# RoPE in a fused decoder block: the rotated half by a permutation matmul instead of duplicated projection columns

## The chip, the cores and the metric

One Trainium2 chip; the kernel runs on all 8 cores, each with its own 4 of the 32 sequences (8192 tokens). The metric is device time of the slowest core in microseconds. The program has two parts: a preparation that scales and casts the weights to bf16 and builds diagonal matrices for the convolutions, all stored to DRAM, and then 16 tiles of 512 tokens.

## The reference

```
h = rms_norm(x, ln_mix_pre)
conv_in, q, k, v, g_conv, g_attn = split(h @ w_in)      # 2048, 1024, 128, 128, 1024, 1024
u = conv_in[:, :1024] * sigmoid(conv_in[:, 1024:])
u = silu(layer_norm(depthwise_conv31(u)))               # -> y_conv = u @ w_conv_out
q, k = apply_rope(q), apply_rope(k)                     # 16 and 2 heads of 64
y_attn = sliding_window_sink_attention(q, k, v) @ w_attn_out   # window 128
x = x + rms_norm((sig(g_conv) * y_conv + sig(g_attn) * y_attn) @ w_out)
h = rms_norm(x); up = depthwise_conv3(h @ w_up)         # 2 x 2816
x = x + rms_norm((silu(gate) * val) @ w_down)

def apply_rope(x, cos, sin):
    x1, x2 = split(x, 2, axis=-1)
    return concatenate([x1 * cos - x2 * sin, x2 * cos + x1 * sin])
```

Within a head of 64 the rope is x * cos + rot(x) * (signed sin), where rot swaps the two halves of 32 and the sign sits in the sine table.

## The kernel before, in words

Activations are kept transposed (channels on the 128 partitions, 512 tokens in the free dimension). The order of the work on each engine is the order in which the Python program lists the operations: a small scheduler (`Prog`) keeps one list for each engine, in program order, and adds semaphore waits from keys read and written (`ps0` to `ps7` are PSUM banks, `rt0`, `sig0`, `usq0` and so on are regions of one SBUF arena; regions that overlap conflict). ScalarE, VectorE and GpSimd also wait for their own earlier results. Nothing is reordered. Most matmuls have line 334 (`MM`), ScalarE's operations 305 and 306 (`ACT`), VectorE's 312 and 313 (`TS`), 317 (`STT`), 321 (`TT`), 324 (`CP`); a tile's name is mostly `arena`.

Preparation (lines 394 to 452): `build_diags` writes 13 groups of up to 31 scaled 128x128 identities (VectorE) and stores them; `prep` loads a weight in pieces of 128 rows by up to 2048 columns (SP queue), converts each on ScalarE or VectorE in turn, and stores it in bf16 (ScalarE's queue). Two staging slots alternate for both. The order is the diagonals, then w_in, the two output projections, w_up, w_down. The layout of w_in, 6528 columns, is made by the host: it holds the 1024 q columns and 128 k columns twice, the second time with the halves of each head swapped.

Each tile goes through `phase_A1` (conv projections and gate), `rope_tables`, `phase_B` (31-tap convolution as matmuls with diagonals, and the sums for the layer norm in banks 5 and 6), `ln_head` (its mean and reciprocal deviation: VectorE, with Square and Sqrt on ScalarE), `phase_A2`, `phase_C` (attention), `phase_D` (output projections, merge, norm) and `phase_E` (feed-forward). Projections go chunk by chunk: 8 matmuls of 128x512 into the next of four rotating banks (`proj_chunk`, `next_bank`).

The change is in `phase_A2` (line 541). For c = 0 to 7 it projects q (bank bq) and its rotated copy (bank br), takes bq * cos and br * sin on VectorE, and adds them on GpSimd; then `ln_apply(c)` (line 611) normalizes chunk c of the convolution branch: two VectorE operations and a Silu on ScalarE. The same is done for k, without ln_apply, then 32 small matmuls for V, and 16 gate chunks, each with a Tanh on ScalarE.

Of the kernel before, what the change touches and what calls it, by code (L numbers as in the profile page):

```python
# [6 lines left out]
F32 = mybir.dt.float32  # L7
BF16 = mybir.dt.bfloat16
I32 = mybir.dt.int32
AF = mybir.ActivationFunctionType  # L10
ALU = mybir.AluOpType
# [163 lines left out]
O_G1, O_G3, O_BG, O_CW, O_CB, O_LG, O_LB, O_FW, O_FB, O_IF, O_SG = 0, 8, 16, 32, 280, 288, 296, 304, 436, 480, 481  # L175
# [4 lines left out]
def build_program():  # L180
    nc = bass.Bass("TRN2", target_bir_lowering=False)
    x_d = nc.dram_tensor("x", [8192, 1024], F32, kind="ExternalInput").ap()
    pos_d = nc.dram_tensor("pos", [4, 2048], I32, kind="ExternalInput").ap()
    win_d = nc.dram_tensor("w_in_p", [1024, 6528], F32, kind="ExternalInput").ap()
    wb_d = nc.dram_tensor("w_b_p", [1024, 2048], F32, kind="ExternalInput").ap()
    wout_d = nc.dram_tensor("w_out", [1024, 1024], F32, kind="ExternalInput").ap()
    wup_d = nc.dram_tensor("w_up_p", [1024, 5632], F32, kind="ExternalInput").ap()
# [1 line left out]
    prm_d = nc.dram_tensor("prm", [128, NPRM], F32, kind="ExternalInput").ap()  # L189
    rowp_d = nc.dram_tensor("rowp", [1, NROW], F32, kind="ExternalInput").ap()  # L190
    y_d = nc.dram_tensor("y", [8192, 1024], F32, kind="ExternalOutput").ap()
    wA = nc.dram_tensor("wA", [13, 128, 8, 512], BF16).ap()
    wB = nc.dram_tensor("wB", [4, 128, 8, 512], BF16).ap()
    wC = nc.dram_tensor("wC", [2, 128, 8, 512], BF16).ap()
    wD = nc.dram_tensor("wD", [11, 128, 8, 512], BF16).ap()
# [8 lines left out]
    wring = sb("wring", [128, NWSLOT, 8, 512], BF16)  # L204
    wflat = wring.rearrange("p s k t -> p s (k t)")
    hTm = sb("hTm", [128, 4, 1024], BF16)
    hTa = sb("hTa", [128, 8, 512], BF16)
# [8 lines left out]
    ident = sb("ident", [128, 128], BF16)  # L216
# [8 lines left out]
    ps = nc.alloc_psum_tensor("ps", [128, 8, 512], F32).ap()  # L225

    def sub(off, n):
        return arena[:, off:off + n]
# [3 lines left out]
    usq = sub(8432, 1024).rearrange("p (c t) -> p c t", c=2)  # L232
# [5 lines left out]
    attnT = sub(27888, 4096).rearrange("p (c t) -> p c t", c=8)  # L238
    mergedT = sub(31984, 4096).rearrange("p (c t) -> p c t", c=8)
    diag = sub(36080, 4096).rearrange("p (s k t) -> p s k t", s=2, k=16)  # L240
    posi = sub(40176, 1024).bitcast(I32)
    cosT = sub(41200, 1024).bitcast(F32)
    sinT = sub(42224, 1024).bitcast(F32)
    rt = [sub(43248, 1024).bitcast(F32), sub(44272, 1024).bitcast(F32)]
# [13 lines left out]
    R = P.region  # L258
# [30 lines left out]
        R("raw%d" % n, 33792 + n * 516 + 2, 33792 + (n + 1) * 516)  # L289
    R("fx0", 39440, 40464)  # L290
    R("fx1", 40464, 41488)
    R("posi", 40176, 41200)
    R("cosT", 41200, 42224)
    R("sinT", 42224, 43248)
# [25 lines left out]
    def TT(eng, out, in0, in1, op, reads, writes):  # L320
        return P.op(eng, lambda e: e.tensor_tensor(out=out, in0=in0, in1=in1, op=op), reads, writes)  # L321
# [33 lines left out]
    def wload(src):  # L355
        slot = wctr[0] % NWSLOT
        wctr[0] += 1
        w = src.shape[-1]
        DMA("sp", wring[:, slot, :, 0:w], src, (), ["wr%d" % slot])
        return slot  # L360
# [33 lines left out]
    def prep(src, dst, KC, C, gain_off):  # L394
        for kc in range(KC):
            c0 = 0
            while c0 < C:
                cw = min(2048, C - c0)
                slot = pc[0] % 2
                DMA("sp", stin[:, slot, 0:cw], src[kc * 128:(kc + 1) * 128, c0:c0 + cw], (), ["stin%d" % slot])  # L400
                eng = "act" if pc[0] % 2 == 0 else "dve"
                o_ap = stout[:, slot, 0:cw]
                i_ap = stin[:, slot, 0:cw]
                rd = ["stin%d" % slot, "prm"]
                wr = ["stout%d" % slot]
                if gain_off is None:
                    if eng == "act":
                        ACT(o_ap, i_ap, AF.Copy, rd, wr)
                    else:
                        CP("dve", o_ap, i_ap, rd, wr)  # L410
                else:
                    g = pcol(gain_off, kc)
                    if eng == "act":
                        ACT(o_ap, i_ap, AF.Identity, rd, wr, scale=g)
                    else:
                        TS("dve", o_ap, i_ap, g, None, ALU.mult, None, rd, wr)
                u0 = c0 // 512
                w = min(512, cw)
                nu = cw // w
                d_ap = dst[u0:u0 + nu, :, kc, 0:w].rearrange("u p c -> p u c")  # L420
                s_ap = stout[:, slot, 0:cw].rearrange("p (u c) -> p u c", u=nu)
                stores.append(DMA("act", d_ap, s_ap, ["stout%d" % slot], ()))
                pc[0] += 1
                c0 += cw
# [3 lines left out]
    def build_diags(dst, cols):  # L428
        slot = pc[0] % 2
        pc[0] += 1  # L430

        def fn(e):
            ins = None
            for m, col in enumerate(cols):
                ins = e.tensor_scalar(out=stbf[:, slot, m, :], in0=ident, scalar1=prm[:, col:col + 1],  # L435
                                      scalar2=None, op0=ALU.mult)
            return ins
        P.op("dve", fn, ["ident", "prm"], ["stin%d" % slot])
        n = len(cols)
        stores.append(DMA("act", dst[:, 0:n * 128], stbf[:, slot, 0:n, :].rearrange("p m t -> p (m t)"),  # L440
                          ["stin%d" % slot], ()))

    for c in range(8):
        build_diags(wF[c], [O_CW + c * 31 + k for k in range(31)])
    for u in range(5):
        chs = range(10 * u, min(44, 10 * u + 10))
        build_diags(wG[u], [O_FW + ch * 3 + k for ch in chs for k in range(3)])
    prep(win_d, wA, 8, 6528, O_G1)
    prep(wb_d, wB, 8, 2048, None)
    prep(wout_d, wC, 8, 1024, None)  # L450
    prep(wup_d, wD, 8, 5632, O_G3)
    prep(wdn_d, wE, 22, 1024, None)

# [60 lines left out]
    def proj_chunk(slot, j, which="a"):  # L514
        b = next_bank()
        hT = hTa if which == "a" else hTb
        MM(ps[:, b, :], [(wring[:, slot, kc, j * 128:(j + 1) * 128], hT[:, kc, :]) for kc in range(8)],
           ["wr%d" % slot] + (HTA if which == "a" else HTB), ["ps%d" % b])
        return b
# [19 lines left out]
                    ["ps%d" % bv, "sig%d" % sl], ["uT%d" % c])  # L539

    def phase_A2(i):
        for u in range(4):
            slot = wload(wA[4 + u])
            for half in range(2):
                c = 2 * u + half
                bq = proj_chunk(slot, 2 * half)
                br = proj_chunk(slot, 2 * half + 1)
                if c % 2 == 0:
                    r0, r1, k0, k1 = rt[0], rt[1], "rt0", "rt1"
                else:  # L550
                    r0, r1, k0, k1 = sig[:, 0, :], sig[:, 1, :], "sig0", "sig1"
                TT("dve", r0, ps[:, bq, :], cosT, ALU.mult, ["ps%d" % bq, "cosT"], [k0])
                TT("dve", r1, ps[:, br, :], sinT, ALU.mult, ["ps%d" % br, "sinT"], [k1])
                TT("pool", qT[:, c, :], r0, r1, ALU.add, [k0, k1], ["qT%d" % c])
                ln_apply(c)
        slot = wload(wA[12][:, :, 0:384])
        bq = proj_chunk(slot, 0)
        br = proj_chunk(slot, 1)
        TT("dve", rt[0], ps[:, bq, :], cosT, ALU.mult, ["ps%d" % bq, "cosT"], ["rt0"])
        TT("dve", rt[1], ps[:, br, :], sinT, ALU.mult, ["ps%d" % br, "sinT"], ["rt1"])  # L560
        TT("pool", kT[0][0:64, 128:640], rt[0][0:64, :], rt[1][0:64, :], ALU.add, ["rt0", "rt1"], ["kT"])
        TT("pool", kT[1][64:128, 128:640], rt[0][64:128, :], rt[1][64:128, :], ALU.add, ["rt0", "rt1"], ["kT"])
        for s in range(4):
            MM(ps[:, 7, s * 128:(s + 1) * 128],
               [(hTa[:, kc, s * 128:(s + 1) * 128], wring[:, slot, kc, 256:384]) for kc in range(8)],
               ["wr%d" % slot] + HTA, ["ps7"])
        ACT(V[:, 1:5, :, 0:64], ps[:, 7, :].rearrange("p (s g d) -> p s g d", s=4, g=2), AF.Copy, ["ps7"], ["V"])
        for u in range(4):
            slot = wload(wA[8 + u])
            for j in range(4):  # L570
                cc = 4 * u + j
                b = proj_chunk(slot, j)
                dst = gcT[:, cc, :] if cc < 8 else gaT[:, cc - 8, :]
                ACT(dst, ps[:, b, :], AF.Tanh, ["ps%d" % b, "hb"], ["g%d" % cc], scale=0.5, bias=hb[:, cc:cc + 1])
# [260 lines left out]
def _host_layout(inputs):  # L835
    f = np.float32
    w_in = np.asarray(inputs["w_in"], f)[0]
    cols = []
    for c in range(8):
        cols += list(range(c * 128, (c + 1) * 128)) + list(range(1024 + c * 128, 1024 + (c + 1) * 128))  # L840
    d = np.arange(64)
    rot = (d + 32) % 64
    for c in range(8):
        for perm in (d, rot):
            for h in (c, 8 + c):
                cols += list(2048 + h * 64 + perm)
    cols += list(range(3328, 5376))
    for perm in (d, rot):
        for g in range(2):
            cols += list(3072 + g * 64 + perm)  # L850
    cols += list(range(3200, 3328))
    w_in_p = np.ascontiguousarray(w_in[:, np.array(cols)])
    wco = np.asarray(inputs["w_conv_out"], f)[0]
# [56 lines left out]
```

How the kernel before makes its waits and increments, by code:

```python
            def run(e, eng):  # L125
                for r in self.ops[e]:
                    for e2, i2 in r["waits"].items():
                        eng.wait_ge(csem[e2], self.ops[e2][i2]["cval"])
                    dw = {}
                    for (e2, i2) in r["dma_waits"]:
                        q, s, v = dma_sem_val(e2, i2)
                        dw[(q, s)] = max(dw.get((q, s), 0), v)
                    for (q, s), v in dw.items():
                        eng.wait_ge(dsem[q][s], v)
                    if r["fn"] is None:
                        continue
                    if r["dma"]:
                        j = r["dma_j"]
                        if j >= N:
                            eng.wait_ge(dsem[e][j % N], 16 * (j // N))
                    ins = r["fn"](eng)
                    if r["dma"]:
                        ins.then_inc(dsem[e][r["dma_j"] % N], 16)
                    elif r["signal"]:
                        ins.then_inc(csem[e], 1)
                if e == "sp":
                    dw = {}
                    for (e2, i2) in final_waits:
                        q, s, v = dma_sem_val(e2, i2)
                        dw[(q, s)] = max(dw.get((q, s), 0), v)
                    for (q, s), v in dw.items():
                        eng.wait_ge(dsem[q][s], v)
```

## Time and profile before

| what | value |
|---|---|
| timed runs | 7252.22, 7660.71, 7786.34 us (median 7660.71) |
| profiled execution | 6971.3 us |
| span of its slowest core (first to last instruction) | 6969.8 us |
| spans of the eight cores | 6955.2 to 6969.8 us |
| mean granted TensorE clock | 0.963 to 0.965 of 2.4 GHz |
| first tile's start on TensorE | 535.6 us after the span's start |
| DMA moved | 992 MB in the span |

Read it so: the profiled execution is the one whose rows stand below; it was shorter than each of the three timed runs. Busy shares are of the span; the first twelfth of the span is the preparation, in which TensorE has no work. A busy TensorE counts the modelled length of overlapping matmuls (0.38 us each), while in a dense stretch a new one starts every 0.22 us.

### The profile page before, as it was taken

What the parts mean: (1) busy time and instruction counts of PE and PEld (TensorE: products, weight loads), DVE (VectorE), ACT (ScalarE), POOL (GpSimd) and SP (SyncE); (2) the same over time, 40 slices, a digit from 0 to 9 for tenths busy, and PEclk for the clock granted to TensorE, in tenths of its full rate; (3) what the DMA queues carried; (4) which work ended last, traced back from release to release, by engine and by line L of the source; (5) the groups of instructions that cost most, each with busy time, mean ns of one, the idle gap of its engine ahead of it and who ended that gap; (6) DMA issues with size and microseconds to landing.
All of it is one profiled execution on the core that took longest, in us unless ns stands there. A gap on an engine that the chain in (4) does not pass through costs nothing.

```text
span 6969.8 us, 90774 instructions; the slowest of 8 cores (6955.2 to 6969.8 us)
## 1 busy us (share of the span) xinstructions
PE 5805.7 (83%) x28720; PEld 2674.3 (38%) x29280; DVE 2044.0 (29%) x4677; ACT 2073.5 (30%) x3410; POOL 759.4 (11%) x2025
## 2 busy tenths in 40 slices
PE   0008898998989898998989899898989989898998
PEld 0004343444434344444434344343434444343443
DVE  4112323232332323232332423233242322323232
ACT  0112323233332323333232333323233232323233
POOL 0000101011010101101110101101010110101011
PEclk9999999999999999999999999999999999999999
DMA  6874434333343433334333333433343333434333
GB/s 213 259 243 157 147 122 148 123 131 140 129 157 117 153 118 121 148 119 167 120 141 129 140 130 113 167 126 153 117 152 112 137 143 132 154 112 158 116 113 119
DMA packets 192001, 992.48 MB, mean 142 GB/s; under 512 B 16304, under 2 KB 70192, under 8 KB 121776
## 3 DMA queue, kind: packets, MB, share of 16 engines
q1 hardware_dynamic: 142592, 903.66, 36.3%
q10 hardware_dynamic: 48944, 82.98, 3.2%
q8 instruction: 248, 4.06, 0.2%
q14 instruction: 217, 1.78, 0.1%
HBM read 903.60 MB, written 82.97 MB: 142 GB/s over the span
## 4 chain that ended last, share of the span: by engine, by line
PE 74%; DVE 9%; DMA 6%; issue 5%; ACT 4%; POOL 1%; DVEq 0%; ACTq 0%; POOLq 0%; SPq 0%
PE ps L334 73%; ACT junk L305 2%; DMA wA<-arena 2%; DVE arena L666 2%; ACT arena L306 2%; DMA wD<-arena 2%; DVE xbuf L317 1%; DVE arena L321 1%; PE ps L342 1%; DVE arena L435 1%; DVE ps L608 1%; DMA wE<-arena 1%; DVE arena L312 1%; POOL st L321 1%; DVE arena L317 1%
## 5 line engine op out<-in xcount | busy, mean ns | idle before, releaser
L334 PE MATMUL ps<-hTa,wring 128*128 128x512 bf16 x6256 | 1405.3, 383 | 50.2 <-DVE arena L321 40.9
L334 PE MATMUL ps<-hTb,wring 128*128 128x512 bf16 x5534 | 1367.7, 389 | 29.9 <-DVE hTb L324 23.8
L334 PE MATMUL ps<-arena,wring 128*128 128x512 bf16 x5888 | 1335.6, 384 | 40.1 <-DVE arena L324 25.3
L306 ACT ACTIVATE arena<-ps 128x512 bf16<-128x512 f32 (+1 forms) x1392 | 812.7, 619 | 1534.3 <-PE ps L334 1362.0
L334 PE MATMUL ps<-arena 128*128 128x512 bf16 x4802 | 1175.1, 381 | 70.1 <-POOL arena L324 30.3
L334 PEld LDWEIGHTS ps<-hTa,wring 128*128 128x128 bf16 x6400 | 628.6, 99 | 814.2 <-issue 86.1
L334 PEld LDWEIGHTS ps<-arena,wring 128*128 128x128 bf16 x6016 | 591.9, 99 | 767.6 <-issue 77.1
L334 PEld LDWEIGHTS ps<-hTb,wring 128*128 128x128 bf16 x5632 | 557.9, 100 | 713.9 <-issue 96.6
L342 PE MATMUL ps<-ident,hTm 128*128 128x128 bf16 x1024 | 98.5, 254 | 764.9 <-DVE hTm L312 752.8
L334 PEld LDWEIGHTS ps<-arena 128*128 128x128 bf16 x4928 | 479.8, 98 | 659.4 <-issue 90.7
L317 DVE SCALAR_TENSOR_TENSOR arena<-ps,prm_sb,arena 128x512 bf16<-128x512 f32 x352 | 264.2, 750 | 1356.1 <-ACT arena L306 941.9
L321 POOL TENSOR_TENSOR arena<-arena 128x512 bf16<-128x512 f32 x256 | 324.7, 1268 | 2546.9 <-DVE arena L321 1312.6
L306 ACT ACTIVATE arena<-ps,prm_sb 128x512 f32<-128x512 f32 (+1 forms) x608 | 403.4, 685 | 639.3 <-PE ps L334 620.3
L305 ACT ACTIVATE junk<-ps 128x512 bf16<-128x512 f32 x256 | 152.8, 597 | 1110.6 <-PE ps L334 1094.4
L317 DVE SCALAR_TENSOR_TENSOR arena<-arena,ps 128x512 f32<-128x512 bf16 (+1 forms) x384 | 264.0, 687 | 640.7 <-PE ps L334 322.3
L342 PEld LDWEIGHTS ps<-ident,hTm 128*128 128x128 bf16 x1024 | 79.6, 114 | 796.8 <-issue 782.7
L306 ACT ACTIVATE arena<-arena,prm_sb 128x512 bf16<-128x512 f32 (+3 forms) x172 | 158.9, 924 | 671.3 <-DVE arena L321 252.1
L321 POOL TENSOR_TENSOR st<-st,mhalf 128x1 f32<-128x1 f32 x256 | 158.9, 621 | 1638.9 <-DVE st L313 1638.9
L321 DVE TENSOR_TENSOR arena<-ps,rowp_sb 128x512 f32<-128x512 f32 x256 | 176.9, 691 | 532.4 <-ACT junk L305 527.3
L324 POOL COPY rawhalo<-arena 128x2 bf16<-128x2 bf16 x704 | 129.7, 184 | 1563.5 <-ACT arena L306 1558.7
L334 PE MATMUL ps<-wring,arena 128*128 128x512 bf16 x1008 | 227.0, 381 | 54.3 <-POOL arena L321 42.1
L306 ACT ACTIVATE arena<-ps,hb 128x512 bf16<-128x512 f32 x256 | 175.9, 687 | 267.2 <-PE ps L334 267.2
(66 smaller groups left out, 2983.3 us busy)
## 6 DMA issues: line engine op xcount, KB each, us to landing
wring<-wA SPq DMA_DIRECT2D x192, 1024.0 KB, 5.0
wring<-wD SPq DMA_DIRECT2D x176, 1024.0 KB, 7.9
wring<-wF SPq DMA_DIRECT2D x128, 992.0 KB, 5.2
arena<-wE SPq DMA_DIRECT2D x32, 2816.0 KB, 20.1
wring<-wB SPq DMA_DIRECT2D x64, 1024.0 KB, 4.8
arena<-wG SPq DMA_DIRECT2D x64, 960.0 KB, 6.2
xbuf<-x SPq DMA_DIRECT2D x16, 2048.0 KB, 11.0
wring<-wC SPq DMA_DIRECT2D x32, 1024.0 KB, 6.2
```

The lines of the kernel that those rows point to most:

```text
L305: return e.activation(out=out, in_=in_, func=func, scale=scale, bias=bias, accum_out=accum)
L306: return e.activation(out=out, in_=in_, func=func, scale=scale, bias=bias)
L312: return e.tensor_scalar(out=out, in0=in0, scalar1=s1, scalar2=None, op0=op0)
L317: return P.op("dve", lambda e: e.scalar_tensor_tensor(out=out, in0=in0, scalar=scalar, in1=in1, op0=op0, op1=op1), reads, writes)
L321: return P.op(eng, lambda e: e.tensor_tensor(out=out, in0=in0, in1=in1, op=op), reads, writes)
L324: return P.op(eng, lambda e: e.tensor_copy(out=out, in_=in_), reads, writes)
L334: ins = e.matmul(out, lhsT=l, rhs=r, start=(start and i == 0), stop=(stop and i == n - 1))
L342: ins = e.transpose(out=o, in_=i_, identity=ident)
L435: ins = e.tensor_scalar(out=stbf[:, slot, m, :], in0=ident, scalar1=prm[:, col:col + 1], scalar2=None, op0=ALU.mult)
L608: P.op("dve", lambda e: e.reciprocal(out=ps[:, 5, :], in_=var), ["tB0"], ["ps5"])
L666: ins = e.tensor_scalar(out=attn_tm[:, asl, h * 64:(h + 1) * 64], in0=o3[:, cc, 0:64], scalar1=st[:, 16 + 4 * bank2 + cc:17 + 4 * bank2 + cc],
```

## The change

w_in keeps one copy of each q and k column (5376 columns, 11 blocks of 512 instead of 13; q takes 2 blocks of 4 chunks). At the start of `phase_A2` VectorE builds Rm, a 128x128 matrix that swaps the halves of each head, from four column blocks of the identity. For each chunk of q and for k ScalarE copies the projection from PSUM to SBUF (bf16, regions usq0 and usq1), one matmul with Rm writes its rotation to the next bank, and the products with cos and sin follow as before. Pieces of the preparation that are wider than 512 columns are cut to a multiple of 512. The diagonals of the 31-tap convolution are built behind w_in, those of the 3-tap one behind the output projections.

```diff
-    win_d = nc.dram_tensor("w_in_p", [1024, 6528], F32, kind="ExternalInput").ap()
+    win_d = nc.dram_tensor("w_in_p", [1024, 5376], F32, kind="ExternalInput").ap()
-    wA = nc.dram_tensor("wA", [13, 128, 8, 512], BF16).ap()
+    wA = nc.dram_tensor("wA", [11, 128, 8, 512], BF16).ap()
...
+    Rm = sub(36080, 128)
...
                 cw = min(2048, C - c0)
+                if cw > 512 and cw % 512:
+                    cw = (cw // 512) * 512
...
+    prep(win_d, wA, 8, 5376, O_G1)
     for c in range(8):
         build_diags(wF[c], [O_CW + c * 31 + k for k in range(31)])
+    prep(wb_d, wB, 8, 2048, None)
+    prep(wout_d, wC, 8, 1024, None)
     for u in range(5):
...
-    prep(win_d, wA, 8, 6528, O_G1)
-    prep(wb_d, wB, 8, 2048, None)
-    prep(wout_d, wC, 8, 1024, None)
...
     def phase_A2(i):
-        for u in range(4):
+        for (d0, s0) in ((0, 32), (32, 0), (64, 96), (96, 64)):
+            CP("dve", Rm[:, d0:d0 + 32], ident[:, s0:s0 + 32], ["ident"], ["Rm"])
+
+        def rope_chunk(bq, sl, r0, r1, k0, k1):
+            ACT(usq[:, sl, :], ps[:, bq, :], AF.Copy, ["ps%d" % bq], ["usq%d" % sl])
+            br = next_bank()
+            MM(ps[:, br, :], [(Rm, usq[:, sl, :])], ["Rm", "usq%d" % sl], ["ps%d" % br])
+            TT("dve", r0, ps[:, bq, :], cosT, ALU.mult, ["ps%d" % bq, "cosT"], [k0])
+            TT("dve", r1, ps[:, br, :], sinT, ALU.mult, ["ps%d" % br, "sinT"], [k1])
+
+        for u in range(2):
             slot = wload(wA[4 + u])
-            for half in range(2):
-                c = 2 * u + half
-                bq = proj_chunk(slot, 2 * half)
-                br = proj_chunk(slot, 2 * half + 1)
+            for j in range(4):
+                c = 4 * u + j
+                bq = proj_chunk(slot, j)
...
-                TT("dve", r0, ps[:, bq, :], cosT, ALU.mult, ["ps%d" % bq, "cosT"], [k0])
-                TT("dve", r1, ps[:, br, :], sinT, ALU.mult, ["ps%d" % br, "sinT"], [k1])
+                rope_chunk(bq, c % 2, r0, r1, k0, k1)
                 TT("pool", qT[:, c, :], r0, r1, ALU.add, [k0, k1], ["qT%d" % c])
                 ln_apply(c)
-        slot = wload(wA[12][:, :, 0:384])
+        slot = wload(wA[10][:, :, 0:256])
         bq = proj_chunk(slot, 0)
-        br = proj_chunk(slot, 1)
...
+        rope_chunk(bq, 0, rt[0], rt[1], "rt0", "rt1")
```

## Rows read from the trace of the kernel before

**Rows 1.** The page: span, busy times of the engines, chain that ended last by engine.
```profile
span 6969.8 us, 90774 instructions; the slowest of 8 cores (6955.2 to 6969.8 us)
...
PE 5805.7 (83%) x28720; PEld 2674.3 (38%) x29280; DVE 2044.0 (29%) x4677; ACT 2073.5 (30%) x3410; POOL 759.4 (11%) x2025
...
PE 74%; DVE 9%; DMA 6%; issue 5%; ACT 4%; POOL 1%; DVEq 0%; ACTq 0%; POOLq 0%; SPq 0%
```

**Rows 2.** Timeline of TensorE, first tile: start us, us, what, count, idle before it.
```profile
631.79 0.38 PE L334 MATMUL ps<-arena,ones 128*128 128x512 bf16 x1 [0.20 <-ACT arena L306]
632.00 7.07 PE L334 MATMUL ps<-hTa,wring 128*128 128x512 bf16 x31
641.62 26.02 PE L334 MATMUL ps<-hTa,wring 128*128 128x512 bf16 x110 [2.55 <-DVE arena L321]
667.48 1.95 PE L334 MATMUL ps<-wring,hTa 128*128 128x128 bf16 x32
```

**Rows 3.** The same in the ninth tile.
```profile
3845.20 7.07 PE L334 MATMUL ps<-hTa,wring 128*128 128x512 bf16 x31
...
3878.98 1.95 PE L334 MATMUL ps<-wring,hTa 128*128 128x128 bf16 x32
```

**Rows 4.** Timeline of VectorE, first tile, from the reciprocal of ln_head on.
```profile
636.61 3.36 DVE L608 RECIPROCAL ps<-arena 128x512 f32<-128x512 f32 x1 [2.10 <-ACT arena L306]
640.08 0.70 DVE L317 SCALAR_TENSOR_TENSOR ps<-arena,ps 128x512 f32<-128x512 f32 x1
640.68 1.28 DVE L321 TENSOR_TENSOR arena<-ps,arena 128x512 f32<-128x512 f32 x2
641.88 1.47 DVE L321 TENSOR_TENSOR arena<-arena,ps 128x512 f32<-128x512 bf16 x2
643.26 1.28 DVE L321 TENSOR_TENSOR arena<-ps,arena 128x512 f32<-128x512 f32 x2
```

**Rows 5.** Timeline of ScalarE, first tile: end of phase_B, Sqrt, first Silu, V copy.
```profile
630.38 1.26 ACT L306 ACTIVATE arena<-ps,prm_sb 128x512 bf16<-128x512 f32 x2 [5.87 <-PE ps L334]
...
643.42 1.28 ACT L306 ACT_TABLE_LOAD   x1 [6.92 <-DVE arena L321]
644.72 0.81 ACT L306 ACTIVATE arena<-arena,prm_sb 128x512 bf16<-128x512 f32 x1
...
669.52 0.60 ACT L306 ACTIVATE V<-ps 128x512 bf16<-128x512 f32 x1 [2.13 <-PE ps L334]
671.25 0.69 ACT L306 ACTIVATE arena<-ps,hb 128x512 bf16<-128x512 f32 x1 [1.13 <-PE ps L334]
```

**Rows 6.** Instructions by line and shape: busy us, mean ns, idle before, releasers.
```profile
L306 ACT ACTIVATE arena<-ps 128x512 bf16<-128x512 f32 x1200 | 674.1, 600 | 1048.1 <-PE ps L334 1046.3 <-remote 1.1
...
L324 DVE CAST arena<-arena 128x512 int32<-128x512 f32 x32 | 13.7, 427 | 3.3
...
L327 DVE MEMSET mhalf<- 128x8 f32 x1 | 0.1, 65 | 0.0
```

**Rows 7.** Timeline of VectorE in attention: two small operations, the second needs the first.
```profile
700.71 0.16 DVE L321 TENSOR_TENSOR st<-ps,esink 128x4 f32<-128x4 f32 x1 [32.27 <-PE ps L334]
700.98 0.18 DVE L660 RECIPROCAL st<-st 128x4 f32<-128x4 f32 x1
```

**Rows 8.** Stretches: length, busy PE, PEld, DVE, ACT, POOL, granted clock, DMA share, GB/s.
```profile
642.00:644.00 2.00, 2.00 (x6) 0.69 (x5) 1.90 (x4) 0.58 (x1) 1.27 (x1) 0.50 0.82 277
...
767.00:774.00 7.00, 4.31 (x25) 1.96 (x24) 4.43 (x9) 3.00 (x8) 1.47 (x2) 1.00 0.00 0
```

**Rows 9.** Preparation of w_in: VectorE's conversions, then DMA issues with us to landing.
```profile
218.30 1.29 DVE L312 TENSOR_SCALAR arena<-arena,prm_sb 128x2048 bf16<-128x2048 f32 x1 [8.43 <-DMA wA<-arena]
229.31 1.28 DVE L312 TENSOR_SCALAR arena<-arena,prm_sb 128x2048 bf16<-128x2048 f32 x1 [9.72 <-DMA wA<-arena]
238.46 1.28 DVE L312 TENSOR_SCALAR arena<-arena,prm_sb 128x2048 bf16<-128x2048 f32 x1 [7.87 <-DMA wA<-arena]
...
arena<-w_in_p SPq DMA_DIRECT2D x24, 1024.0 KB, 6.8
...
wC<-arena ACTq DMA_DIRECT2D x8, 256.0 KB, 5.9
```

More of the change, by code:

```diff
@@ L291, in build_program @@
     R("fx1", 40464, 41488)
+    R("Rm", 36080, 36208)
     R("posi", 40176, 41200)
@@ L551, in phase_A2 @@
                     r0, r1, k0, k1 = sig[:, 0, :], sig[:, 1, :], "sig0", "sig1"
-                TT("dve", r0, ps[:, bq, :], cosT, ALU.mult, ["ps%d" % bq, "cosT"], [k0])
-                TT("dve", r1, ps[:, br, :], sinT, ALU.mult, ["ps%d" % br, "sinT"], [k1])
+                rope_chunk(bq, c % 2, r0, r1, k0, k1)
                 TT("pool", qT[:, c, :], r0, r1, ALU.add, [k0, k1], ["qT%d" % c])
                 ln_apply(c)
-        slot = wload(wA[12][:, :, 0:384])
+        slot = wload(wA[10][:, :, 0:256])
         bq = proj_chunk(slot, 0)
-        br = proj_chunk(slot, 1)
-        TT("dve", rt[0], ps[:, bq, :], cosT, ALU.mult, ["ps%d" % bq, "cosT"], ["rt0"])
-        TT("dve", rt[1], ps[:, br, :], sinT, ALU.mult, ["ps%d" % br, "sinT"], ["rt1"])
+        rope_chunk(bq, 0, rt[0], rt[1], "rt0", "rt1")
         TT("pool", kT[0][0:64, 128:640], rt[0][0:64, :], rt[1][0:64, :], ALU.add, ["rt0", "rt1"], ["kT"])
@@ L564, in phase_A2 @@
             MM(ps[:, 7, s * 128:(s + 1) * 128],
-               [(hTa[:, kc, s * 128:(s + 1) * 128], wring[:, slot, kc, 256:384]) for kc in range(8)],
+               [(hTa[:, kc, s * 128:(s + 1) * 128], wring[:, slot, kc, 128:256]) for kc in range(8)],
                ["wr%d" % slot] + HTA, ["ps7"])
@@ L568, in phase_A2 @@
         for u in range(4):
-            slot = wload(wA[8 + u])
+            slot = wload(wA[6 + u])
             for j in range(4):
@@ L841, in _host_layout @@
     d = np.arange(64)
-    rot = (d + 32) % 64
     for c in range(8):
-        for perm in (d, rot):
-            for h in (c, 8 + c):
-                cols += list(2048 + h * 64 + perm)
+        for h in (c, 8 + c):
+            cols += list(2048 + h * 64 + d)
     cols += list(range(3328, 5376))
-    for perm in (d, rot):
-        for g in range(2):
-            cols += list(3072 + g * 64 + perm)
+    cols += list(range(3072, 3200))
     cols += list(range(3200, 3328))
```

## The prediction

> **What bounds the kernel now.** I began with the page: TensorE is busy for 83% of the span and carries 74% of the chain that ended last [rows 1]. So a change that takes matmuls away looks like a gain, and the question is whether the place it takes them from is paced by TensorE, and still would be. I therefore read the timeline of the stretch that the change rewrites, engine by engine, in the first and in the ninth of 16 tiles.
>
> TensorE enters phase A2 at 632.00, runs 32 projection matmuls (four chunks: q and its rotated copy for c = 0 and 1), stops at about 639.1, resumes at 641.62 and reaches the V matmuls at 667.48 [rows 2]. That is 35.5 us for 144 matmuls; in the ninth tile 33.8 [rows 3]. Twelve tiles are like the first and four like the ninth: mean 35.1. One matmul is issued every 0.216 us (31 from 632.00, and 144 x 0.216 = 31.1), one q step (16 matmuls) takes 3.46.
>
> The stop is the layer norm's tail on VectorE. The reciprocal of 512 columns holds it for 3.36 us, one more operation follows at 640.08, and only then do the rope products start, at 640.68 [rows 4]. Until then all four rotating PSUM banks are full. In a saturated stretch one q step costs VectorE 2.58 us (640.68 to 643.26): two rope products, then the two operations of ln_apply [rows 4]. Below 3.46, so the q loop is paced by TensorE now. ScalarE has one Silu of 0.81 us in each step [rows 5]; nothing waits for it.
>
> **The change part by part.**
>
> *Removed:* per tile 8 x 8 + 8 = 72 matmuls of the rotated columns. *Added:* 9 matmuls with Rm. By matmul count alone: 63 x 0.216 = 13.6 us a tile, 218 us in all. I don't book this, because of what the new steps wait for.
>
> *The new chain.* In the changed q step ScalarE copies the projection to SBUF, TensorE multiplies it by Rm, VectorE forms r1 from the result, then ln_apply's two operations, then ScalarE's Silu. The next step's copy stands on ScalarE's queue behind this Silu, and TensorE's queue holds the next rotation behind that copy. So each step closes a loop through three engines, and steps can't overlap. Its terms:
> - copy 0.60 [rows 6]; from the end of an activation to the matmul that waits for it 0.15 (630.38 + 1.26 to 631.79) [rows 5, 2];
> - rotation matmul 0.38 [rows 2]; from its end to VectorE 0.11, an estimate between the 0.15 just read and the 0.07 below;
> - r1, then ln_apply: 2.07, from 641.28 (r1 starts half way through the pair 640.68 to 641.88) to 643.35; from there to ScalarE 0.07 (643.42) [rows 4, 5];
> - Silu 0.81, of which some 0.10 overlaps the next instruction, as back-to-back pairs do: 0.70.
>
> The sum is 4.08 us a step against 3.46. With both hand-overs to and from TensorE at nothing it is 3.8; either way above 3.46. The next projection (8 x 0.216 = 1.73) lies inside the wait, and so does r0.
>
> *The start.* Before, four chunks hide under the layer norm's tail; now one does (1.73 us), since TensorE's next instruction is rotation 0. It waits for Rm, whose four copies stand on VectorE behind the whole layer norm head, from 640.7 (8.7 after the start). A copy of 32 columns isn't in the trace: it lies between 0.065 (8 columns) and 0.43 (512 columns) [rows 6]; dependent small operations start 0.27 apart [rows 7]. I take 0.25 each, 1.0 in all (bounds 0.3 and 1.7). Rotation 0 then starts at 9.8, r1 at 10.3, ln_apply ends at 12.4, the table load before the first Silu (1.28, it is not covered before either) and the Silu bring the copy of step 1 to 14.5, and rotation 1 to 15.25. The copy needs no table load of its own: the V copy stands between Silu and Tanh without one [rows 5]; if it did, it would add 2.56 a step, the upper bound.
>
> *The end.* From rotation 1 seven more steps (c = 2 to 7 and k) of 4.08 lead to rotation k at 43.8, and V starts at 44.0. Against 35.1 that is 8.9 us later in each tile. V, gates and all that follows hang on the same queue, and nothing later catches up: the gates are TensorE's 128 matmuls without a gap.
>
> *The clock.* A stop of 2.5 us is followed by a stretch at granted 0.50, the 1.2 GHz level [rows 8]; the 7.8 us stop of the new start will be too. Rotation 0 and projection 1 then take 3.84 instead of 1.95, which still fits into the wait. After that TensorE is busy 1.95 of 4.08, 48%. A stretch with 62% busy kept the full clock [rows 8]. I take it that the clock comes back within two or three steps, and charge 1.1 us a tile (bounds 0 and 6). Together 10.0 a tile, 160 in all.
>
> *The preparation.* One row block of w_in takes 20.2 us (218.30 to 238.46), of which 11.0 lie between the third piece's conversion and that of the next block's first (218.30 to 229.31) [rows 9]. Its pieces go from 2048, 2048, 2048, 384 to 2048, 2048, 1024, 256 columns: the same count, and the last two shrink. The third's store of 256 KB then lands in 5.9 us, and what is left in the 11.0 is the next block's first load, 6.8 behind a conversion of 1.3 [rows 9], some 8.5: 2.5 less. By columns it would be 1152/6528 of 20.2, 3.5 less. I take 3.0 for each of 8 blocks, 24 in all (bounds 10 and 28). The new order of the diagonal builds adds one more start-up of the load stream (some 8 us) and hides another behind the setup: +4 (bounds -8 and +12). Sum -20. Loads of weights in the tiles fall from 13 to 11 per tile in the projections; they are off the path, worth 0.
>
> **Sum.** The profiled execution took 6971.3 (span 6969.8). 6971 + 160 - 20 = 7111, or 2.0% more.
>
> The three timed runs took 7252 to 7786 with median 7660.7, 689 us above the profiled one; no trace shows where. If the excess lies in the 74% of the span that TensorE paces, a matmul takes 13% longer, 0.245. Then the old section is 32 x 0.245 hidden by the tail, a start again at 9.6, and 112 x 0.245 = 27.4: 37.0. The new one is hardly longer than before (the loop has one matmul in it): 44.0. The difference is 7.0 + 1.1 = 8.1 a tile, 130 in all, and the forecast 7661 + 130 - 20 = 7770, 1.4% more. A measurement of this kernel can tell about 2% from no change.
>
> **The rivals.**
>
> *1. The clock stays at 1.2 GHz in the whole q loop.* For it: the loop starts there, and 48% is under the 62% that kept it. Against it: at that level TensorE is busy 80% of a step, which looks dense. A step is then paced by nine matmuls and the copy: 3.84 + 0.16 + 0.11 + 0.60 + 0.15 = 4.86, 0.8 more, times seven: 5.5 a tile instead of 1.1. That adds 70: 7840 (7181 beside the profile).
>
> *2. The rotation hides, and the change pays.* It decides itself at one point: whether the copy of step c+1 gets past the Silu of step c. If it does, VectorE's 2.58 paces the loop: V at 9.8 + 8 x 2.58 = 30.4, and a tile saves 4.7 by the profile and 6.6 at the timed runs' pace: 7660 - 106 - 20 = 7535. If even the stop at the start hid, the full matmul price holds: 63 x 0.245 x 16 = 247, 7393. Against it: the order of both queues follows the order in which the program lists the operations, ln_apply(c) ahead of rope_chunk(c+1), and the Silu of step c starts 2.6 us after rotation c does (0.38 + 0.11 + 2.07 + 0.07), while projection c+1 is done after 2.1, so the copy is the one that is held.
>
> *3. Dense matmuls are what is slow in the timed runs.* If the 689 us lie in half of TensorE's time only, the dense half to which this section belongs, a matmul there takes 0.27: old section 9.6 + 112 x 0.27 = 39.8, new one 44.0, difference with the clock's share 5.3 a tile: 7661 + 85 - 20 = 7725, 0.8% more. The profile, at 0.216 in every dense stretch, doesn't show such a state. The Trainium skill describes it: TensorE: Matmul & The Clock Gate, Part 1, says that a peak-current limiter takes a die to 13/16 of the clock once three of its cores run dense matmuls. By that page a matmul would take 0.266; the trace of this case contradicts it for the profiled execution.
>
> **How the numbers follow.** Forecast 0.50, rival 1 0.20, rival 2 0.12, rival 3 0.18. The predicted time is the forecast's, 7770. The range must take in that the timed runs of one kernel lie 7% apart: from 7110 (the forecast at the profile's pace) to 7930 (the slowest timed run with the forecast's 1.4% and a little). Slower by over 2%: all of rival 1 and two fifths of the forecast, whose two readings lie at 1.4% and 2.0%: 0.40. Faster by over 2%: most of rival 2, 0.10. Within 2%: 0.50.
>
> **What would show it.** In the profile after: V starts some 44 us after the first matmul of A2 and not 35; TensorE's wait for ScalarE's arena copies grows by about 2 us for each of 8 steps a tile, some 250 us in all; a single stop of 7 to 8 us after the first eight matmuls; VectorE's r1 every 4.1 us; granted clock below 1.00 after the stop. The forecast is wrong if rotations follow each other at 3.4 us or less, if ScalarE loads a table at each copy, if Rm's copies take over 2 us, or if the first tile starts much earlier or later than 20 us before its present place.

## The result, and the profile after

The changed kernel is slower: 1.0234 of the kernel before, 95% interval 1.0216 to 1.0251. Its profiled stretch and those of before are compared on core 5, whose granted clock knows only 1.00 and 0.50 in both: span 7121.0 us against 6967.7, 153 us more. The median over all executions is 7338.2 us beside 7335.0 for the kernel before; in many of them, of either kernel, cores of one half of the chip ran at a lower granted clock for part of the time, which the ratio and the times named below leave out: without it the changed kernel took 7133 to 7144 us.

TensorE does less and waits more. The page of core 5, its busy times and the chain that ended last:

```profile
PE 5725.6 (80%) x28272; PEld 2588.9 (36%) x28272; DVE 2053.1 (29%) x4741; ACT 2156.5 (30%) x3554; POOL 758.9 (11%) x2025
...
PE 71%; DVE 11%; ACT 6%; issue 6%; DMA 5%; POOL 1%; DVEq 0%; ACTq 0%; POOLq 0%; SPq 0%
```

Before, TensorE was busy for 5840.2 us on this core and carried 76% of the chain, ScalarE 4%.

The waits of TensorE on core 5 (who waited for whom: us in total, times, longest):

```profile
PE ps L344 <- DVE hTm L314: 721.2, 50, 505.8
PE ps L336 <- ACT arena L308: 265.1, 231, 2.7
PE ps L336 <- DVE arena L326: 148.9, 27, 8.2
```

The longest of the first row is the preparation: the first tile now starts after 505.8 us. It was 536.4 on this core, so 30.6 us are won there. The second row held 56.1 us before; 209 us are new and stand for the copies (some 250 were forecast). The third held 25 us before; what is new is the stop at each tile's start, behind Rm's copies, while the wait for VectorE's tensor-by-tensor products, where the old stop stood, falls from 51.2 to 13.7 us.

Where the time went shows in the timeline of TensorE, core 5, second tile (start, length, what; in brackets the idle time before it):

```profile
1013.84 1.89 PE L336 MATMUL ps<-hTa,wring 128*128 128x512 bf16 x8
1023.59 0.58 PE L336 MATMUL ps<-arena 128*128 128x512 bf16 x1 [7.87 <-DVE arena L326]
1023.97 3.52 PE L336 MATMUL ps<-hTa,wring 128*128 128x512 bf16 x8
1029.18 0.38 PE L336 MATMUL ps<-arena 128*128 128x512 bf16 x1 [1.68 <-ACT arena L308]
1029.39 1.89 PE L336 MATMUL ps<-hTa,wring 128*128 128x512 bf16 x8
1033.42 0.38 PE L336 MATMUL ps<-arena 128*128 128x512 bf16 x1 [2.14 <-ACT arena L308]
...
1059.89 0.38 PE L336 MATMUL ps<-arena 128*128 128x512 bf16 x1 [2.06 <-ACT arena L308]
1060.11 1.95 PE L336 MATMUL ps<-wring,hTa 128*128 128x128 bf16 x32
```

One projection, a stop of 7.87 us, then rotation 0 (the single matmuls `ps<-arena` are the rotations), projection 1, a wait for ScalarE, rotation 1, and so on. V starts 46.3 us after A2 does; over the 16 tiles the mean is 46.6, against 34.9 on this core before [rows 2, 3]. That makes 11.7 us a tile, 187 in all. V and the gates take 0.5 us more a tile (8 in all): in five of the 16 tiles they start at granted 0.50, which before they never did. With the 30.6 of the preparation this gives 165. The missing 11 us are won outside A2, mostly between a tile's attention and the next tile's A2 (336.2 us for 336.8); which operation wins them is open.

ScalarE and VectorE in the same tile:

```profile
1027.73 0.82 ACT L308 ACTIVATE arena<-arena,prm_sb 128x512 bf16<-128x512 f32 x1
1028.45 0.58 ACT L308 ACTIVATE arena<-ps 128x512 bf16<-128x512 f32 x1
1031.97 0.81 ACT L308 ACTIVATE arena<-arena,prm_sb 128x512 bf16<-128x512 f32 x1 [2.94 <-DVE arena L323]
1032.70 0.58 ACT L308 ACTIVATE arena<-ps 128x512 bf16<-128x512 f32 x1
```

```profile
1022.44 1.00 DVE L326 COPY arena<-ident 128x32 bf16<-128x32 bf16 x4
...
1029.20 1.29 DVE L323 TENSOR_TENSOR arena<-ps,arena 128x512 f32<-128x512 f32 x2 [2.85 <-ACT arena L308]
1030.41 1.47 DVE L323 TENSOR_TENSOR arena<-arena,ps 128x512 f32<-128x512 bf16 x2
```

Read it as one loop: the Silu at 1027.73, the copy on its heels at 1028.45, rotation 1 at 1029.18, the products r0 and r1 from 1029.20, ln_apply from 1030.41 to 1031.88, the next Silu at 1031.97, the next copy at 1032.70, rotation 2 at 1033.42. The copy comes right behind the Silu, though the projection that it copies was ready before the Silu began (1029.39 + 1.89). It is so in seven of this tile's eight steps; in the other the projection ran at the lower clock and ended after the Silu.

### The profile page after: what moved, and what is told of

It reads as the page before. It is cut to its first block, busy times and chain, and to the rows that moved or that the text cites. A ratio compares the mean times of both kernels' runs of the same rounds, so it can differ in the third digit from the quotient of the medians.

```text
span 7425.2 us, 89842 instructions; the slowest of 8 cores (7115.7 to 7425.2 us)
## 1 busy us (share of the span) xinstructions
PE 6061.5 (82%) x28272; PEld 2674.8 (36%) x28272; DVE 2054.1 (28%) x4741; ACT 2162.0 (29%) x3554; POOL 758.8 (10%) x2025
## 4 chain that ended last, share of the span: by engine, by line
PE 72%; DVE 11%; issue 5%; ACT 5%; DMA 5%; POOL 1%; DVEq 0%; ACTq 0%; POOLq 0%; SPq 0%
PE ps L336 71%; DVE arena L323 3%; ACT arena L308 3%; DVE arena L676 2%; ACT junk L307 2%; DMA wD<-arena 1%; DMA wA<-arena 1%; DVE xbuf L319 1%; PE ps L344 1%; DVE arena L439 1%; DMA wE<-arena 1%; DVE ps L618 1%; POOL st L323 1%; DVE arena L319 1%; DMA wB<-arena 0%
## 5 line engine op out<-in xcount | busy, mean ns | idle before, releaser
L336 PE MATMUL ps<-arena 128*128 128x512 bf16 x5072 | 1324.5, 399 | 390.8 <-ACT arena L308 208.5
L336 PE MATMUL ps<-hTb,wring 128*128 128x512 bf16 x5632 | 1454.4, 406 | 17.7 <-DVE hTb L326 17.7
L336 PE MATMUL ps<-arena,wring 128*128 128x512 bf16 x6016 | 1424.4, 400 | 30.7 <-DVE arena L326 21.4
L308 ACT ACTIVATE arena<-ps 128x512 bf16<-128x512 f32 (+2 forms) x1536 | 901.7, 616 | 1656.6 <-PE ps L336 1497.3
L336 PE MATMUL ps<-hTa,wring 128*128 128x512 bf16 x5248 | 1333.0, 418 | 2.4 <-DVE hTa L326 1.2
L336 PEld LDWEIGHTS ps<-arena 128*128 128x128 bf16 x5072 | 510.2, 101 | 1132.7 <-issue 741.9
L336 PEld LDWEIGHTS ps<-arena,wring 128*128 128x128 bf16 x6016 | 609.6, 102 | 823.0 <-issue 305.3
L336 PEld LDWEIGHTS ps<-hTb,wring 128*128 128x128 bf16 x5632 | 575.1, 103 | 766.3 <-issue 339.5
L336 PEld LDWEIGHTS ps<-hTa,wring 128*128 128x128 bf16 x5248 | 546.8, 105 | 712.4 <-issue 338.5
L336 PE MATMUL ps<-wring,arena 128*128 128x512 bf16 x1024 | 246.7, 404 | 51.9 <-POOL arena L323 42.1
## 6 DMA issues: line engine op xcount, KB each, us to landing
arena<-wE SPq DMA_DIRECT2D x32, 2816.0 KB, 20.6
```

Source lines behind the costliest of these rows:

```text
L308: return e.activation(out=out, in_=in_, func=func, scale=scale, bias=bias)
L336: ins = e.matmul(out, lhsT=l, rhs=r, start=(start and i == 0), stop=(stop and i == n - 1))
```

## The experiments

The theory: the copy of step c+1 is held by the Silu of step c, which closes the loop. The rivals: the added operations cost what they cost in any order; the clock; the start alone; TensorE itself. "V at 37.0" below means that V starts 37.0 us after A2's first matmul, on average over the 16 tiles; in the changed kernel it is 46.6. The expectations name runs by label: e3_fill is run 3, e4_r0_first run 4, e6_rope_first run 7.

**1. The copy ahead of the Silu.** `proj_copy` is a projection with ScalarE's copy, `rope_tail` the rotation with r0 and r1.

```diff
-                bq = proj_chunk(slot, j)
...
-                rope_chunk(bq, c % 2, r0, r1, k0, k1)
-                TT("pool", qT[:, c, :], r0, r1, ALU.add, [k0, k1], ["qT%d" % c])
-                ln_apply(c)
...
+        bq = proj_copy(0)
+        for c in range(8):
...
+            rope_tail(bq, c % 2, r0, r1, k0, k1)
+            TT("pool", qT[:, c, :], r0, r1, ALU.add, [k0, k1], ["qT%d" % c])
+            bq = proj_copy(c + 1)
+            ln_apply(c)
```

> The changed kernel, but the projection and the copy of step c+1 are listed ahead of ln_apply(c), so that ScalarE's copy no longer stands behind the Silu of step c. Loop theory (the loss is that copy waiting for the Silu): a step falls from 4.4 us to 2.85 (rotation to the end of the next projection 2.1, copy 0.6, hand-over 0.15), V starts about 33 us after the start of A2 and not 46.5, some 13.5 us less in each of 16 tiles: 6900 us beside the 7121 to 7133 of the changed kernel, about 1% under the kernel before. Rival, fixed cost (a copy, a matmul and two hand-overs cost what they cost, in whatever order): within 20 us of the changed kernel. Rival, clock (the half-level stretches of the q loop are the loss): the granted clock has to rise to 1.00 and the step stays over 4 us.

Measured: 6973 and 6980 us; the kernel before took 6969 to 6987 beside it. V at 37.0 (core 1). TensorE, second tile:

```profile
1008.40 0.59 PE L336 MATMUL ps<-arena 128*128 128x512 bf16 x1 [7.94 <-DVE arena L326]
...
1013.10 0.38 PE L336 MATMUL ps<-arena 128*128 128x512 bf16 x1 [0.89 <-ACT arena L308]
1013.32 1.89 PE L336 MATMUL ps<-hTa,wring 128*128 128x512 bf16 x8
1016.15 0.38 PE L336 MATMUL ps<-arena 128*128 128x512 bf16 x1 [0.94 <-ACT arena L308]
```

The wait before a rotation falls from 2.14 to 0.9 us, the step at full clock from 4.24 to 3.05, the mean of steps 2 to 8 from 4.41 to 3.16. The same operations on the same engines, in another order, give back 9.6 us a tile: the fixed cost rival is out. But that only draws level with the kernel before, where 1% less was expected. I had set the step at 2.85 and forgotten the first, which runs at the lower clock and takes 4.70; the size is therefore 150 us and not 220.

**2. Rm built ahead of the layer norm.**

```diff
+        for (d0, s0) in ((0, 32), (32, 0), (64, 96), (96, 64)):
+            CP("dve", Rm[:, d0:d0 + 32], ident[:, s0:s0 + 32], ["ident"], ["Rm"])
         ln_head()
         phase_A2(i)
```

> The changed kernel, with Rm's four copies listed ahead of ln_head instead of behind it. Loop theory: only the start changes, rotation 0 no longer waits for Rm but for its copy, and r0 of step 0 starts 1.0 us earlier; V starts 1.0 us earlier in each tile, 16 us in all, steps unchanged at 4.4. If the stop at the start were mainly Rm's, the 7.9 us stop would go and 5 us or more a tile with it (80 us).

Measured: 7111 us, V at 45.5 (core 1), 1.1 us earlier, as expected. TensorE, second tile:

```profile
1023.43 0.38 PE L336 MATMUL ps<-arena 128*128 128x512 bf16 x1 [3.36 <-ACT arena L308]
1023.65 2.65 PE L336 MATMUL ps<-hTa,wring 128*128 128x512 bf16 x8
1032.35 0.59 PE L336 MATMUL ps<-arena 128*128 128x512 bf16 x1 [6.05 <-ACT arena L308]
```

The stop doesn't go, it is cut in two: rotation 0 runs early, and rotation 1 then waits for the first Silu, which stands behind the whole layer norm.

**3. Seven more matmuls behind each q projection.** TensorE then has 16 matmuls in a step instead of 9.

```diff
                 bq = proj_chunk(slot, j)
+                MM(ps[:, 4, :], [(ident, hTa[:, kc, :]) for kc in range(7)], ["ident"] + HTA, ["ps4"])
```

> The changed kernel, with 7 more matmuls (identity times an activation block, to a bank that A2 doesn't use) behind each of the 8 q projections; their result is not used. TensorE then does twice the work in the q loop. Loop theory: they fit into the 2.1 us in which it waits, so V starts no later, and as they keep the granted clock at 1.00 the step falls from 4.39 to about 4.25, V some 1 us earlier: 0 to 16 us less in all. Clock rival: more than 2 us a tile less, 30 us and more in all. If TensorE's own work paced the loop, 7 x 0.216 = 1.5 us a step would be added, 12 us a tile, 190 in all.

Measured: 7123 us, V at 45.5 (core 1), 1.1 us earlier and not 12 later. TensorE, second tile:

```profile
1035.73 0.38 PE L336 MATMUL ps<-arena 128*128 128x512 bf16 x1 [0.34 <-ACT arena L308]
1035.95 1.89 PE L336 MATMUL ps<-hTa,wring 128*128 128x512 bf16 x8
1037.67 1.67 PE L336 MATMUL ps<-hTa,ident 128*128 128x512 bf16 x7
1039.97 0.38 PE L336 MATMUL ps<-arena 128*128 128x512 bf16 x1 [0.62 <-ACT arena L308]
```

56 matmuls more in each tile cost nothing, the plainest sign that matmuls taken out of this loop win nothing. In the changed kernel an average of 20 of the 46.6 us up to V stand at granted 0.50 (core 5). Here it is 6.8, nearly all in the first step, and the 1.1 us gained are what the clock had cost in the steps behind it.

**4. r0 ahead of the copy.** The scheduler makes a second reader of a PSUM bank on another engine wait for the first, so in the changed kernel r0 waits for the copy (1029.20 above).

```diff
+            TT("dve", r0, ps[:, bq, :], cosT, ALU.mult, ["ps%d" % bq, "cosT"], [k0])
             ACT(usq[:, sl, :], ps[:, bq, :], AF.Copy, ["ps%d" % bq], ["usq%d" % sl])
...
-            TT("dve", r0, ps[:, bq, :], cosT, ALU.mult, ["ps%d" % bq, "cosT"], [k0])
```

> The changed kernel, with the product r0 = projection x cos listed ahead of the copy of the same PSUM bank. Both read one bank, and the scheduler makes the later reader wait for the earlier one: in the changed kernel r0 waits for the copy and pushes r1 back. Loop theory: r0 now runs while the Silu of the step before holds ScalarE; r1 follows the rotation directly, the step is 0.15 us shorter, V 1.1 us earlier in each tile, 17 us in all. Fixed cost rival: no change, or more, since the copy now waits for r0 (0.7 us a step, 90 in all).

A miss, in the other direction: the span of core 1 is 7194 us, V at 50.5 (core 1), 4.0 later. TensorE, then VectorE and ScalarE, second tile:

```profile
1033.59 0.38 PE L336 MATMUL ps<-arena 128*128 128x512 bf16 x1 [2.08 <-ACT arena L308]
1033.80 3.15 PE L336 MATMUL ps<-hTa,wring 128*128 128x512 bf16 x8
1038.76 0.38 PE L336 MATMUL ps<-arena 128*128 128x512 bf16 x1 [1.81 <-ACT arena L308]
...
1042.86 0.38 PE L336 MATMUL ps<-arena 128*128 128x512 bf16 x1 [1.99 <-ACT arena L308]
```

```profile
1037.13 0.69 DVE L323 TENSOR_TENSOR arena<-ps,arena 128x512 f32<-128x512 f32 x1 [0.98 <-PE ps L336]
```

```profile
1037.91 0.60 ACT L308 ACTIVATE arena<-ps 128x512 bf16<-128x512 f32 x1 [0.86 <-DVE arena L323]
```

A step at full clock takes 4.10 (1038.76 to 1042.86), 0.14 less than 4.24, as expected. But where the projection runs at the lower level it ends late (1033.80 + 3.15), r0 starts only then, the copy waits for r0, and the step takes 5.17. The first copy, too, now stands behind r0 and so behind the layer norm head: rotation 0 starts 11.2 us after A2 does and not 9.8, which is 1.4 of the 4.0 us.

**5. The same with the fillers of run 3,** to separate the clock from the wait.

> The run with r0 ahead of the copy (e4_r0_first) and the one with filler matmuls (e3_fill) together; the fillers' result is not used. Alone the first lost 4 us a tile, though its steps at full clock took 4.10 to 4.21. Clock theory: the loss came from steps at granted 0.50, in which the projection ends late, r0 waits for it and the copy waits for r0; with the fillers the clock stays at 1.00 and every step after the first two takes 4.10 to 4.2; V starts at 45 to 46.5 us, not 50.5, and the whole is near 7110 to 7130. Wait theory (putting r0 ahead of the copy costs by itself, at any clock): V stays at 49 us or later, 7170 or more.

Measured: V at 46.5 (core 5), span of that core 7140 us, 10 above what was expected. TensorE, second tile:

```profile
1039.04 0.38 PE L336 MATMUL ps<-arena 128*128 128x512 bf16 x1 [0.48 <-ACT arena L308]
...
1043.14 0.38 PE L336 MATMUL ps<-arena 128*128 128x512 bf16 x1 [0.48 <-ACT arena L308]
```

4.10 us, and 4.10 to 4.21 up to the end of the loop: the clock had stretched run 4's steps, which made some 2.5 us of its loss of 4.0. The rest isn't the clock's: rotation 0 comes 1.4 us later than in the changed kernel here too (mean; 1.5 in this tile), and the first step, with the fillers at the lower level, takes 6.35. Together they eat the gain of the seven others, and V stands where it stood in the changed kernel, 1.0 us later than in run 3. So r0 ahead of the copy costs more at the start of each tile than it wins in the steps.

**6. The old order of the preparation,** with the smaller w_in.

```diff
-    prep(win_d, wA, 8, 5376, O_G1)
     for c in range(8):
         build_diags(wF[c], [O_CW + c * 31 + k for k in range(31)])
-    prep(wb_d, wB, 8, 2048, None)
-    prep(wout_d, wC, 8, 1024, None)
     for u in range(5):
...
+    prep(win_d, wA, 8, 5376, O_G1)
+    prep(wb_d, wB, 8, 2048, None)
+    prep(wout_d, wC, 8, 1024, None)
```

> The changed kernel, with the preparation in the order of before (all diagonals first, then w_in and the others); w_in keeps its 5376 columns. The first tile began 30.6 us earlier after the change. Size theory: nearly all of that is the smaller w_in, 24 to 28 us; then the first tile starts within 6 us of where it does in the changed kernel, at about 506 to 512 us after the span's start. Order rival: the new order hides the diagonal builds under transfers; then the start moves back by 10 us or more, to 516 us or later. Tiles unchanged.

Measured: 7126 us, first tile at 494 to 506 us over the eight cores, against 500 to 510 in the changed kernel and 525 to 541 before. Conversions on VectorE (core 1), which answer to [rows 9]:

```profile
182.85 1.29 DVE L314 TENSOR_SCALAR arena<-arena,prm_sb 128x2048 bf16<-128x2048 f32 x1 [9.28 <-DMA wA<-arena]
190.44 0.76 DVE L314 TENSOR_SCALAR arena<-arena,prm_sb 128x1024 bf16<-128x1024 f32 x1 [6.31 <-DMA wA<-arena]
200.14 1.29 DVE L314 TENSOR_SCALAR arena<-arena,prm_sb 128x2048 bf16<-128x2048 f32 x1 [8.94 <-DMA wA<-arena]
```

This row block takes 17.3 us where that of [rows 9] took 20.2; from first to last block on core 1 the mean is 17.0 against 20.6, 3.6 a block or 29 us. All of the gain is the size of w_in. The new order gives nothing: averaged over the eight cores the first tile starts at 499.4 us in the old order, 504.4 in the new one and 532.8 before. That is one execution of each, with a spread of some 12 us between cores, but it points to the new order costing some 5 us, near the 4 that the forecast charged.

**7 and 8. Rotation first, with and without the change.** Both kernels get the same new order: q and k right behind phase_B, then ln_head, V, and the gates with ln_apply among them. The kernel with Rm also lists each projection and copy one chunk ahead (`bqs`, `proj_copy`, `rope_tail`; run 8's edit is the same without these).

```diff
-                ln_apply(c)
...
+        bqs = [proj_copy(0)]
+        for c in range(8):
+            bqs.append(proj_copy(c + 1))
...
+            rope_tail(bqs[c], c % 2, r0, r1, k0, k1)
...
+        ln_head()
         for s in range(4):
             MM(ps[:, 7, s * 128:(s + 1) * 128],
...
                 ACT(dst, ps[:, b, :], AF.Tanh, ["ps%d" % b, "hb"], ["g%d" % cc], scale=0.5, bias=hb[:, cc:cc + 1])
+                if 5 <= cc < 13:
+                    ln_apply(cc - 5)
...
-        ln_head()
         phase_A2(i)
```

> The changed kernel, with the rotation freed from the layer norm: q and k chunks come first, each projection and its copy listed one chunk ahead of the rotation that needs it, then ln_head, V, and the gates with ln_apply(0) to (7) behind gate chunks 5 to 12. Loop theory: with the Silu out of the loop a step costs what TensorE needs, 9 matmuls or 1.95 us; V starts some 18.5 us after the start of A2 and not 46.5, the gates still take 27.6 to 29.4 us, granted clock 1.00: 28 us less a tile, 6680 us (0.958 of the kernel before). Fixed cost rival: a step stays above 3 us, 6950 or more. A third case: the layer norm's chain of some 12 us, now beside V and the first gates, holds ScalarE's Tanh and with it TensorE's banks: 3 us a tile back, 6730.

> The kernel before, with duplicated columns, in the same order: q and k first, then ln_head, V, gates with ln_apply behind gate chunks 5 to 12. TensorE's 144 matmuls take 31.1 us, without the 2.5 us stop and without the slow clock behind it: V at 31.2 us and not 35.1, 62 us less in all, 6905 us (0.991). The difference to the run with Rm in this order, 12.7 us a tile and 30 us of preparation, is what the change is worth where nothing but TensorE paces the q loop: some 230 us. If the permutation matmul cost as much as it saves for another reason than the order, both would stand within 50 us of each other.

Measured: 6695 and 6700 us with Rm, 6912 without; the kernel before took 6991 and 7035 beside them, 6969 to 6987 beside runs 1 to 4. TensorE of the first, core 1, second tile:

```profile
976.72 3.61 PE L336 MATMUL ps<-hTa,wring 128*128 128x512 bf16 x16
980.17 0.38 PE L336 MATMUL ps<-arena 128*128 128x512 bf16 x1
980.39 1.89 PE L336 MATMUL ps<-hTa,wring 128*128 128x512 bf16 x8
982.12 0.38 PE L336 MATMUL ps<-arena 128*128 128x512 bf16 x1
...
994.77 0.38 PE L336 MATMUL ps<-arena 128*128 128x512 bf16 x1 [0.62 <-ACT arena L308]
994.99 1.95 PE L336 MATMUL ps<-wring,hTa 128*128 128x128 bf16 x32
```

and of the second, core 1 and then, at the lower clock, core 5's first tile:

```profile
1020.23 31.24 PE L334 MATMUL ps<-hTa,wring 128*128 128x512 bf16 x144
1051.31 1.95 PE L334 MATMUL ps<-wring,hTa 128*128 128x128 bf16 x32
...
654.68 37.98 PE L334 MATMUL ps<-hTa,wring 128*128 128x512 bf16 x144
```

No idle time stands before a rotation but the last, k's, which waits 0.62 us for its copy. A step is 1.95 us, V starts after 18.3 us, and up to V all runs at granted 1.00. With duplicated columns it starts after 31.1, the bare 144 matmuls. So the change is worth 12.8 us a tile and 217 us in all (6912 - 6695) in this order, where some 230 were expected, and costs 162 (7133 - 6971) in the other. The new order alone brings the old kernel about 60, as expected.

**9. V ahead of the last rotation,** on top of run 7.

```diff
-        rope_tail(bqs[8], 0, rt[0], rt[1], "rt0", "rt1")
...
-        ln_head()
         for s in range(4):
             MM(ps[:, 7, s * 128:(s + 1) * 128],
...
+        rope_tail(bqs[8], 0, rt[0], rt[1], "rt0", "rt1")
...
+        ln_head()
```

> The kernel of e6_rope_first, with the 32 V matmuls listed ahead of the last rotation, so that they cover its copy (0.6 us). TensorE gains 0.8 us up to the first gate; the layer norm's chain begins 1 us later, and ScalarE's Tanh behind its Sqrt with it, where TensorE already waited 0.5 us. If that wait grows by the same, nothing is gained: within 8 us of e6_rope_first's 6695; if the banks still cover it, 10 us less.

TensorE from the first gate on, core 5, second tile:

```profile
1035.75 7.07 PE L336 MATMUL ps<-hTa,wring 128*128 128x512 bf16 x32
1044.54 20.88 PE L336 MATMUL ps<-hTa,wring 128*128 128x512 bf16 x96 [1.72 <-ACT arena L308]
```

The stop in the gates, 0.52 us in run 7, grows to 1.72; V comes 1 us earlier; the spans of cores 4 to 7 are 6676 to 6710 us, those of run 7 6661 to 6699. Nothing is gained; run 7 is the best version.

## Why the prediction was right or wrong

**What bounds it; the chain.** Right. The q loop became a loop through ScalarE, TensorE and VectorE, closed by the copy behind the Silu, and run 1 shows that the order alone closes it. Only where the clock is low does TensorE's projection end last instead (one step of eight in the tile shown).

**The start.** Right to a tenth: Rm's four copies 1.00 us, a stop of 7.87, rotation 1 after 15.34 where 15.25 was forecast, and no table load before a copy. (The Trainium skill says why, in ScalarE: Activation LUTs, Table sets: the hidden batching unit: cheap functions such as copy are in every set of tables.)

**The step.** Its terms held, its sum was 0.31 us short: 4.39 on average for 4.08. About 0.15 is r0, which I took to lie inside the wait. The scheduler's rule for two readers of one bank puts it behind the copy, so r1 starts at 1029.81 and not at 1029.67, the end of the rotation and 0.11; run 4's full-clock step of 4.10 confirms it. The rule stands in the quoted program; it was overlooked. The other 0.15 is the lower clock, which the forecast charged apart.

**The clock.** The charge of 1.1 us a tile was near by luck, the picture behind it was wrong. The clock does not come back after two or three steps for good: it changes between its levels all through the loop, and in five tiles of 16 it is still low when V and the gates begin, which is the 0.5 us a tile that the forecast had at nothing. It costs little inside the loop because the projection, even at 1.2 GHz, nearly fits into the wait (run 3).

**The preparation.** 28 us won for the 20 forecast (mean of eight cores; 30.6 on core 5): the smaller w_in brought 33 where I took 24, 3.6 a block for 3.0 and some 4 us that the row blocks don't explain, and the order cost about the 4 that I had charged (run 6).

**The sum** beside the profiled execution was 140 us, 2.0%; the measurement is 162, or 2.3%. The tiles cost 11.7 and 0.5 us each instead of 10.0; the clock's 1.1 is in both, and of the 2.2 between them 1.0 is r0 in seven steps and 0.5 the gates. The rest of the tile and the preparation gave back some 20.

**The step that failed** is the last one, the passage from the profiled execution to the timed runs. There I stretched all matmuls by 13%, which shortened the difference to 110 us and 1.4%, and so put the likeliest outcome within 2%. At the profiled execution's clock the first reading, 2.0%, was the one to keep; it lies at the edge, and r0's 0.15 us a step and the gates' 0.5 a tile put it beyond. Nor are the matmuls of the long executions evenly slower. Their excess over the profiled one goes with the granted clock: the kernel before took 7383 us with four cores at a mean of 0.90, and 8027 with four at 0.81. The three timed runs that I had before me came without a clock; that theirs was low too is inferred. The profile after has a stretch at 0.81 on core 3, in its first tile, beside the last one without it (columns as in [rows 8]; first and third row the q loop, second and fourth V and gates):

```profile
619.70:666.00 46.30, 27.35 (x83) 9.19 (x82) 27.18 (x42) 14.94 (x21) 10.17 (x8) 0.70 0.18 66
666.00:703.00 37.00, 37.00 (x161) 16.75 (x160) 1.05 (x2) 10.94 (x16) 2.52 (x2) 0.78 0.32 114
7098.10:7144.20 46.10, 23.62 (x82) 8.46 (x81) 27.07 (x42) 14.91 (x21) 10.15 (x8) 0.85 0.18 67
7144.20:7173.60 29.40, 29.40 (x161) 14.29 (x160) 1.03 (x2) 10.94 (x16) 2.52 (x2) 1.00 0.42 143
```

V and the gates take 37.0 us for 29.4, the q loop 46.3 for 46.1. That is rival 3's mechanism: dense matmuls are stretched, this loop isn't, and what the change costs shrinks while it lasts. In the kernel before this was not traced; in run 8, its duplicated columns take 37.8 us at granted 0.81 and 31.1 at 1.00. The rule of the Trainium skill on a peak-current limiter (TensorE: Matmul & The Clock Gate, Part 1) names 13/16 of the clock for a whole die. The trace agrees on the size, 0.81, and not on the rest: cores 2 and 3 have it from 521 to 2892 us, cores 0 and 1 from 5160 us on (each counted from its own first instruction), with breaks, the other four never, with all eight at the same work.

**Rival 2** named the point from which it decides, whether the copy gets past the Silu. Moved there by hand it gave V at 37.0. The rival said 30.4: it left out the slow first step, and it let VectorE's 2.58 us pace the rest, while projection, copy and hand-overs take 3.05. With the layer norm moved out as well, nearly the gain by matmul count came, 12.8 us a tile for 13.6.

## What to carry to other kernels

Before booking a removed matmul at its price, write down what paces its loop afterwards: here a copy listed behind another step's activation made a loop through three engines of 4.2 us around 1.95 us of matmuls. On engines that keep program order, list an operation that feeds the next matmul ahead of work that nobody waits for, and put long chains such as a layer norm's tail beside dense matmuls. A test for such a place is to add matmuls there: here 56 more a tile cost nothing, so taking some away could win nothing.

## What the runs showed of the hardware

The granted clock falls without any long stop too: in the changed kernel's q loop, steps with single waits of 2.1 us were followed by projections at the lower level (second tile, core 5: a wait of 2.14 before 1033.42, then a projection of 3.15 us for 1.89). Up to V it stood at 0.50 for 20 of 46.6 us on average, the stop of 7.9 us at the start included, and for 6.8 of 45.5 with waits of 0.5 us in the steps (run 3). With all eight cores at work in the changed kernel, dense stretches ran at 0.81 on two cores while the six others ran them at 1.00, and for part of the run only; the 128 gate matmuls of core 3 took 34.6 us at 0.81 (first tile) and 27.8 at 1.00 (last tile). A table load of 1.28 us is followed by its activation at once (1026.44 and 1027.73 in the changed kernel), with nothing between them.
